# Gate products of a two-layer mixer, issued in units of two k-tiles behind each TensorE turn instead of in half pieces

## The edit

A unit of gate work is now two k-tiles (six matmuls) of a half, so that a half is four units; the accumulation in its bank runs on over the units. The units are spread evenly over the turns in which TensorE has work; before, halves were spread over all entries of the list. In the attention that is 160 units over 148 such turns, where 40 halves stood over 189 entries; in the recurrence 96 units over 23 turns, where 24 halves stood over the same 23. A half's copy by ScalarE now stands behind the first unit of the half after it; before, it stood behind the whole of the half after it.

```diff
+ON_TENSOR = {"scores", "values", "rope", "turn_branch", "level", "state"}
+
 def with_gates(turns, first, last):
-    halves = [(g, s) for g in range(first, last) for s in range(2)]
-    out, n = [], 0
-    for i, turn in enumerate(turns):
+    units = [(g, s, q) for g in range(first, last) for s in range(2) for q in range(KD // 2)]
+    count = sum(turn[0] in ON_TENSOR for turn in turns)
+    out, n, done = [], 0, 0
+    for turn in turns:
         out.append(turn)
-        while n < len(halves) and (i + 1) * len(halves) >= (n + 1) * len(turns):
-            out.append(("gate", *halves[n]))
-            if n:
-                out.append(("gate_out", *halves[n - 1]))
+        done += turn[0] in ON_TENSOR
+        while n < len(units) and done * len(units) >= (n + 1) * count:
+            out.append(("gate", *units[n]))
+            if n and units[n][2] == 0:
+                out.append(("gate_out", *units[n - 1][0:2]))
             n += 1
-    return out + [("gate_out", *halves[-1])]
+    return out + [("gate_out", *units[-1][0:2])]

-def gate_tensor(k, l, g, s):
+def gate_tensor(k, l, g, s, q):
     pe, i = k.pe, k.index[("gate", l, g), 0]
     key = ("gate", l, g, s)
     w, n = k.operands(i)
     a, b = HALVES[s]
-    pe.wait_ge(*k.ready(i))
-    for mark in k.open(key, FILL_BANKS[s]):
-        pe.wait_ge(*mark)
-    for kt in range(n):
+    if q == 0:
+        pe.wait_ge(*k.ready(i))
+        for mark in k.open(key, FILL_BANKS[s]):
+            pe.wait_ge(*mark)
+    for kt in (2 * q, 2 * q + 1):
         ins = multiply(pe, k.view(key, P, 0, b - a), columns_of(w, kt, 0, P), columns_of(k.uT, kt, a, b), kt == 0, kt == n - 1)
-    ins.then_inc(*k.filled(key))
-    k.user_of[i] = key
+    if kt == n - 1:
+        ins.then_inc(*k.filled(key))
+        k.user_of[i] = key
```

## The program it belongs to

```python
for l in range(DEPTH):                                   # DEPTH = 2
    u = rms_norm(h, ln_mix[l])
    (aq, ak, av, bq, bk, bv, cq, ck, cv, dq, dzf, dzb, di, dg, gz) = split_in(u @ w_in[l])
    y_a = windowed_sink_attention(aq, ak, av, attn_sink[l], bias_a)
    y_b = axial_rope_attention(rms_norm(bq), rms_norm(bk), bv, row, col, key_ok)
    y_c = differential_attention(cq, ck, cv, lam, bias_c, key_ok, diff_subnorm[l], lam_init)
    y_d = hgrn2_bidirectional(dq, dzf, dzb, di, dg, ...)
    gate = jax.nn.sigmoid(gz).reshape(Bn, L, N_BRANCH, D_MODEL)      # gz: 4096 columns of u @ w_in
    merged = gate[:, :, 0] * (y_a @ w_branch[l, 0])
    for n, y in enumerate((y_b, y_c, y_d), start=1):
        merged = merged + gate[:, :, n] * (y @ w_branch[l, n])
    h = h + merged @ w_out[l]
    ...                                                  # feed-forward
```

## Where the time went without the edit

| | |
|---|---|
| time, median of 3 runs | 5190.49 us (5187.61 to 5198.02) |
| profiled execution | 5194.83 us, span 5193.4 us |
| granted TensorE clock, mean of the span | 0.874 |
| TensorE matmuls busy | 4293.0 us (83%) |
| VectorE, ScalarE, GpSimd busy | 1616.9 us (31%), 1426.1 us (27%), 1350.0 us (26%) |

### One profiled run, no edit

One profiled execution on the slowest core, in us unless ns is written; L12 is line 12 of the kernel. 1 busy time (PEld: TensorE's weight loads), 2 busy tenths in 40 slices (PEclk: granted clock), 3 DMA queues, 4 the chain that ended last, 5 costly groups with the idle time before them and its releaser, 6 DMA issues. The chain is left out here.

```text
span 5193.4 us, 57755 instructions
## 1 busy us (share of the span) xinstructions
PE 4293.0 (83%) x24468; PEld 3518.7 (68%) x24468; DVE 1616.9 (31%) x2610; ACT 1426.1 (27%) x2399; POOL 1350.0 (26%) x788
## 2 busy tenths in 40 slices
PE   5699779689988898697699983788888889796998
PEld 5577668579856676687599721477776677484776
DVE  1443145410012433344200003344344452213550
ACT  2223232332222223323322103223222231223222
POOL 3111021345432010122445300022222222242543
PEclk9777789789988777798899996799999989997999
DMA  5011111422222010112322261000000001121222
GB/s 168 19 37 37 38 44 59 141 64 90 84 79 64 31 37 31 58 51 81 109 83 90 76 202 67 25 13 13 13 13 13 9 5 34 57 96 54 94 90 77
DMA packets 111197, 317.50 MB, mean 61 GB/s; under 512 B 18714, under 2 KB 29594, under 8 KB 110682
## 3 DMA queue, kind: packets, MB, share of 16 engines
q1 hardware_dynamic: 91440, 275.29, 16.6%
q10 hardware_dynamic: 19500, 38.52, 2.2%
HBM read 285.74 MB, written 32.34 MB: 61 GB/s over the span
## 5 line engine op out<-in xcount | busy, mean ns | idle before, releaser
L189 POOL TENSOR_TENSOR weights_lo<-weights,weights_hi 128x1024 fp32r<-128x1024 f32 (+1 forms) x422 | 904.7, 2145 | 2394.6 <-ACT weights_hi L186 2394.6
L180 PE MATMUL psum<-uT_hi,weights_hi 128*128 128x264 f32 x2816 | 881.8, 313 | 48.3 <-issue 20.3
L180 PE MATMUL psum<-uT_hi,weights_lo 128*128 128x264 f32 x2816 | 861.4, 306 | 0.0
L180 PE MATMUL psum<-uT_lo,weights_hi 128*128 128x264 f32 x2816 | 856.9, 304 | 0.0
L186 ACT ACTIVATE weights_hi<-weights 128x1024 fp32r<-128x1024 f32 (+1 forms) x422 | 404.3, 959 | 1116.3 <-PE psum L180 809.8
L180 PEld LDWEIGHTS psum<-uT_hi,weights_hi 128*128 128x128 f32 x2816 | 595.3, 211 | 90.7 <-issue 60.5
L180 PEld LDWEIGHTS psum<-uT_hi,weights_lo 128*128 128x128 f32 x2816 | 595.6, 212 | 0.0
L180 PEld LDWEIGHTS psum<-uT_lo,weights_hi 128*128 128x128 f32 x2816 | 593.1, 211 | 0.0
L189 POOL TENSOR_TENSOR delta_a<-delta_lt,level_masks 128x768 f32<-128x768 f32 x112 | 194.0, 1748 | 961.3 <-DVE delta_lt L189 623.3
L180 PE MATMUL psum<-hT,weights 128*128 128x512 f32 (+1 forms) x736 | 271.1, 527 | 6.6 <-DVE hT L189 5.5
L180 PE MATMUL psum<-weights_hi,middle_hi 128*16 128x512 f32 (+1 forms) x616 | 243.9, 396 | 11.3 <-POOL middle_lo L189 11.3
(11 more groups left out here) (419 smaller groups left out, 7625.5 us busy)
## 6 DMA issues: line engine op xcount, KB each, us to landing
weights<-in_stream SPq DMA_DIRECT2D x443, 512.0 KB, 3.4
scratch_gate<-yT SPq DMA_DIRECT2D x64, 264.0 KB, 2.1
gate<-scratch_gate SPq DMA_DIRECT2D x64, 264.0 KB, 3.5
scratch_h<-h ACTq DMA_DIRECT2D x16, 512.0 KB, 5.0
weights<-in_stream SPq DMA_DIRECT2D x64, 128.0 KB, 3.0
h<-scratch_h ACTq DMA_DIRECT2D x12, 512.0 KB, 5.4
scratch<-scratch_row ACTq DMA_DIRECT2D x8, 528.0 KB, 11.8
bias_c<-scratch ACTq DMA_DIRECT2D x8, 464.0 KB, 4.9
```

Source lines behind the costliest of these rows:

```text
L180: return self.engine.matmul(*a, **k) if self.engine else SILENT
L189: return self.engine.tensor_tensor(*a, **k) if self.engine else SILENT
```

## A guess before measuring

The prediction took the two attentions to be bound by engines taking turns, with no engine filling them. From 5190 us it took 2 x 40 us of TensorE's idle time, giving 5110 us, range 5015 to 5205 us.

## Timing with the edit

The edit cost 2.5% of the run time.

The kernel became slower: 5325.41 us (median of 4 runs, 5303.07 to 5356.12) against 5194.26 us, a ratio of 1.0252 with a 95% interval of 1.0195 to 1.031. The profiled execution spans 5318.9 us against 5193.4 us. Instruction counts are the same; the granted clock over the whole span fell from 0.874 to 0.857.

The account below looks back on a forecast made before the run.

Parts of the forecast that it names:

- The clock I leave as it is: TensorE's granted clock in the attentions, 0.74 and 0.75, was taken as unchanged: less idle time helps, shorter unbroken runs hurt.
- A unit of six matmuls takes a quarter of a half: In the attentions, a unit was to hold TensorE about 0.8 to 1.4 us, against 5.4 or 3.2 us for a half.
- The idle time of TensorE, 89 and 91 us: Idle time on the path that sets the end of each attention; rather less than half regained, 40 us a layer.
- a score comes at most about 1.4 us late: In the attentions, a score or transpose was to come at most about 1.4 us late instead of 5.4 us.
- In the recurrence I counted nothing: The recurrence keeps about four units, one half, behind each turn, so no gain or loss was counted there.
- The way to slower that I had named: Attention clock at 0.65: TensorE 408 to 464 us, 56 us a layer more against 40 regained, about 5222 us; slower 0.17.

## Afterwards

### Why the prediction was wrong

I predicted 5110 us, faster, from less waiting by turns in the attention. The kernel took 5325 us, against 5194 us before. The main cause is what the short units do on TensorE: the two attentions grew by 47.7 and 42.1 us, in two parts of about the same size. With gate work in runs of six matmuls instead of 24 the granted clock of TensorE fell from 0.74 to 0.67 over the first attention and from 0.75 to 0.69 over the second, and the attentions' own matmuls took 27 and 22 us more. And each step from attention work into a run of gate matmuls and out of it (a seam) costs time; there are 148 such runs in an attention instead of 40, and their seams took 25 us more in each. TensorE's idle time, from which I expected the gain, fell by only 4 and 7 us. The smaller cause is ScalarE's copies, which the change also moved: the recurrences grew by 13.1 and 19.9 us.

- **"The clock I leave as it is" was the first step that failed.** I let less idle time and shorter runs cancel out. Two score matmuls behind a half took 1.12 us and behind a unit 2.07 us, and the scores of the first attention took 100.5 us instead of 73.9 us. Issuing every matmul of a unit twice, with the list unchanged, raised the clock to 0.87 and 0.90; the attentions' own matmuls took 207 and 201 us instead of 260 and 254 us, and 960 matmuls more cost only 33 and 32 us an attention. Leaving half of the products out of units of 12 matmuls lowered the clock from 0.76 and 0.78 to 0.58 and 0.57, and the attentions took 17 and 22 us longer with less work. Both changed the amount of gate work together with the length of its runs. With the amount unchanged, the two attentions ran at 0.67 and 0.69 with runs of six, at 0.76 and 0.78 with runs of 12, and at 0.75 and 0.74 with runs of 24 in the same places. That it is the length of the run alone, and not also its share among the attention's work, is not shown.
- **"A unit of six matmuls takes a quarter of a half" was the second.** I reckoned 0.8 to 1.4 us for it, which puts the seams at nothing. Inside a run a gate matmul starts 0.22 us after the one before at the lower clock and 0.12 us at the higher one. The first matmul of a run took 0.38 and 0.22 us on average in the first attention, the last one 0.34 and 0.20 us. A unit so comes to about 1.6 or 0.9 us (0.38 + 4 x 0.22 + 0.34 and 0.22 + 4 x 0.12 + 0.20), and the seams of an attention to 34 us instead of 9 us. This price is read from the timeline; no run here takes the seams away and keeps the clock.
- **The idle time of TensorE, 89 and 91 us, was not to be had.** I took 40 us of it back in each attention. In the kernels run here, idle time in an attention was 80 to 99 us, with units of 6, 12 or 24 matmuls, with twice the gate work or with half. So it hardly depended on how the gate work was cut. Its largest part in the first attention, the wait in the rotary embedding, was 34.8 us before and 28.2 us after. I had named such waits, and still counted on nearly half.
- **That a score comes at most about 1.4 us late did not shorten the waits.** A unit did hold TensorE for little more than that. But VectorE's waits for the scores of the differential attention went from 74.7 to 113.0 us in all, which fits the slower scores, though no run separates it.
- **In the recurrence I counted nothing, and it grew by 33 us over the two layers.** I looked at TensorE's order, which hardly changes there, and not at ScalarE's. A half's copy now stands directly behind the first unit of the next half, so ScalarE waits there for TensorE (52.8 us in the first recurrence, against 19.5 us before) before it gets to the exponentials of the next level, and VectorE waits for those: 38.2 us, against 4.5 us. With the copies alone put back to a half later the two waits were 14.7 and 2.4 us and the recurrences 186.6 and 194.6 us (187.6 and 190.7 us before the change). That kernel still took 5333.6 us, for its attentions took 560 and 567 us; why they did stays open.
- **The way to slower that I had named was right in direction, and its size was partly luck.** I gave the clock's fall to 0.65 a price of 56 us a layer. TensorE's busy time grew by 53 and 50 us, but only 27 and 22 us of that were the attentions' own matmuls at the lower clock; the rest were seams, which it did not have. Its sum of 5222 us was too low because it still took 40 us of idle time a layer back and left the recurrence out.
- **Where the units stand is not the cause.** Whole halves, counted over TensorE's turns as in the change, took 5211 us (1.0025 of the time before, 1.0015 to 1.0035).

The Trainium skill, page "TensorE: Matmul & The Clock Gate", section "Part 1: The HAM clock gate (the 'warmup' mystery)", says that the default state of the clock is throttled and that activity releases it. This case agrees: more matmuls in the same places made the granted clock rise from 0.67 to 0.87. The page's section "HAM oscillation — how this bites in real kernels" puts a low clock down to idle waits between bursts. That does not tell these kernels apart: their idle time is alike (80 to 99 us an attention) where their clocks go from 0.57 to 0.90.

### What to carry to other kernels

Filler work on TensorE set the clock for the work behind it here, and each run of it cost a seam at either end. So its unit had a smallest useful size: 12 matmuls of 128 x 264 were as good as 24, and six made the attentions 90 us longer, 1.7% of the kernel. Before cutting filler finer, read two things from the timeline of the kernel before: the start-to-start distance of equal matmuls at the end of a run, which tells the clock that the neighbours get, and the first and last matmul of a run, which give the price of one more run. And follow every engine's order through a change of a shared list: here the part that moved ScalarE's copies cost some 30 us (14 and 16 us came back with the copies) in stretches where TensorE's order hardly changed.

### What the runs showed of the hardware that was not expected

TensorE's busy share said little about its clock here: in one stretch with half of the gate work left out it was busy for 49.69 of 50 us at a granted clock of 0.50, and with every gate matmul issued twice it was busy for 46.97 of 50 us at 1.00:

```profile
250.00:300.00 50.00, 46.97 (x325) 36.74 (x323) 18.12 (x42) 10.73 (x29) 7.13 (x3) 1.00 0.16 49
```

In the recurrence of the kernel after, the moved copies also brought two engines together. The timelines of VectorE and of GpSimd:

```profile
843.46 2.48 DVE L194 TENSOR_TENSOR level_eq<-rec_q,level_eq 128x640 f32<-128x640 f32 x1 [6.31 <-ACT level_eq L191]
```

```profile
842.88 2.37 POOL L194 TENSOR_TENSOR weights_lo<-weights,weights_hi 128x1024 fp32r<-128x1024 f32 x1 [10.09 <-ACT weights_hi L191]
```

The VectorE operation takes 2.48 us where it overlaps with GpSimd's, and 0.82 us by itself in the kernel before; its mean over the first recurrence went from 1058 to 1654 ns, and back to 1058 ns with the copies later. The Trainium skill, page "GPSIMD Engine Reference", section "Specifications", says that GpSimd shares its SBUF interfaces with VectorE and contends with VectorE's instructions that have two SBUF inputs; these two operations are such a pair, and the trace agrees.
